# Two sums of the state-space stage on GpSimd, with VectorE's order pipelined over two half tiles

**Trace summary.** The page is one execution under the profiler, slowest core; times in us unless marked ns, Lnnn a source line. Parts: engine busy times, 40 slices in busy tenths (PEclk is TensorE's granted clock), DMA queues, the critical chain, the costliest instruction groups (busy, mean ns, idle before and its releaser), DMA issues.

```text
span 3266.8 us, 55053 instructions; the slowest of 8 cores (3250.0 to 3266.8 us)
## 1 busy us (share of the span) xinstructions
PE 2965.0 (91%) x16755; PEld 1326.7 (41%) x16755; DVE 2147.8 (66%) x3873; ACT 2468.0 (76%) x3129; POOL 441.5 (14%) x612
## 2 busy tenths in 40 slices
PE   5998777789999899989999899989999999899889
PEld 2445455333344333433343334333433334333344
DVE  3782189457854786488647874679467855786576
ACT  4455478787879887988888788888898889887552
POOL 1002000011210111011101120112100210111112
PEclk8999889899999999999999999999999999999999
DMA  8779977484945333543353425334433335232643
GB/s 227 164 198 143 192 117 144 125 193 109 177 129 168 104 110 117 173 122 107 96 172 119 117 75 190 117 91 126 156 123 113 117 119 178 59 92 94 192 116 110
DMA packets 463254, 440.45 MB, mean 135 GB/s; under 512 B 54600, under 2 KB 433624, under 8 KB 459864
## 3 DMA queue, kind: packets, MB, share of 16 engines
q1 hardware_dynamic: 411920, 402.17, 41.3%
q0 software_dynamic: 50880, 34.71, 9.1%
q10 hardware_dynamic: 168, 0.04, 0.0%
HBM read 416.95 MB, written 80.74 MB: 152 GB/s over the span
## 4 chain that ended last, share of the span: by engine, by line
PE 69%; ACT 10%; issue 8%; DVE 6%; DMA 4%; SPq 1%; POOL 1%; DVEq 0%; ACTq 0%; POOLq 0%
PE pp L1368 7%; PE pp L1269 6%; PE pp L1082 6%; PE pp L1371 6%; PE pp L1278 5%; PE pp L1353 4%; PE pp L1086 4%; PE pp L1321 4%; PE pp L1091 4%; PE pp L1220 3%; PE pp L1078 3%; PE pp L1228 3%; PE pp L1126 2%; ACT att_mem L1523 2%; PE pp L1249 2%
## 5 line engine op out<-in xcount | busy, mean ns | idle before, releaser
L1531 ACT ACTIVATE att_mem<-pp 128x1024 bf16<-128x1024 f32 (+2 forms) x576 | 548.3, 952 | 201.8 <-PE pp L1371 197.4
L1516 ACT ACTIVATE att_mem<-pp 128x1024 bf16<-128x1024 f32 (+2 forms) x576 | 547.8, 951 | 187.0 <-PE pp L1357 68.6
L1523 ACT ACTIVATE att_mem<-att_mem 128x1024 bf16<-128x1024 bf16 (+2 forms) x576 | 565.6, 982 | 0.4
L1893 DVE TENSOR_TENSOR att_mem<-att_mem 128x1024 bf16<-128x1024 bf16 (+3 forms) x512 | 337.4, 659 | 302.9 <-ACT att_mem L1523 298.7
L1269 PE MATMUL pp<-work 128*128 128x512 bf16 x1408 | 363.3, 380 | 24.4 <-DVE work L2060 15.2
L1368 PE MATMUL pp<-att_mem,ntri 128*128 128x512 bf16 (+3 forms) x1152 | 334.3, 373 | 41.3 <-ACT att_mem L1523 39.9
L1082 PE MATMUL pp<-work 128*128 128x512 bf16 x1408 | 364.4, 381 | 0.0
L2145 POOL TENSOR_TENSOR work<-work 128x512 bf16<-128x512 f32 x176 | 227.2, 1321 | 795.3 <-ACT work L1637 581.5
L1371 PE MATMUL pp<-att_mem,nones 128*128 128x512 bf16 (+2 forms) x1088 | 313.2, 370 | 0.0
L1353 PE MATMUL pp<-att_mem 64*128 64x512 bf16 (+3 forms) x1152 | 218.5, 375 | 66.1 <-ACT att_mem L1531 63.9
L2054 DVE SCALAR_TENSOR_TENSOR work<-pp,cols,work 128x511 f32<-128x511 f32 x352 | 260.7, 741 | 17.3 <-ACT work L1631 16.0
(11 more groups left out here) (268 smaller groups left out, 4834.4 us busy)
## 6 DMA issues: line engine op xcount, KB each, us to landing
work<-up_bf SPq DMA_DIRECT2D x176, 512.0 KB, 5.4
work<-x SPq DMA_DIRECT2D x64, 512.0 KB, 7.0
work<-w_in_bf SPq DMA_DIRECT2D x32, 1024.0 KB, 8.7
work<-down_bf SPq DMA_DIRECT2D x32, 1024.0 KB, 5.3
work<-w_out_bf SPq DMA_DIRECT2D x16, 1024.0 KB, 6.1
work<-xq_bf SPq DMA_DIRECT2D x16, 1024.0 KB, 7.9
work<-xo_bf SPq DMA_DIRECT2D x16, 1024.0 KB, 7.3
out<-work SPq DMA_DIRECT2D x32, 512.0 KB, 4.2
```

Of the source, the lines that this page charges most:

```text
L1516: act.activation(out=ew_sb[n % 4][:, :, c0:TT], in_=pz[:, :, c0:TT], func=AF.Exp).then_inc(*up("act_e", n))
L1523: act.activation(out=sp_sb[n % 2][:, :, c0:TT], in_=ew_sb[n % 4][:, :, c0:TT], func=AF.Ln, bias=1.0).then_inc(*up("act_sp", n))
L1531: act.activation(out=ew_sb[n % 4][:, :, c0:TT], in_=pz[:, :, c0:TT], func=AF.Exp).then_inc(*up("act_w", n))
L1893: dve.tensor_tensor(out=rn[:, :, c1:TT], in0=ro[:, :, c1:TT], in1=s_[:, :, c1:TT], op=ALU.add).then_inc(*up("dve_R", n))
```

**Timings so far.**

| what | value |
| --- | --- |
| time, median of three runs | 3276.39 us |
| the three runs | 3271.63, 3575.43, 3276.39 us |
| span of the profiled execution, slowest core | 3266.8 us |
| spans of the 8 cores | 3250.0 to 3266.8 us |
| PE busy | 2965.0 us (91%) |
| ACT busy | 2468.0 us (76%) |
| DVE busy | 2147.8 us (66%) |
| POOL busy | 441.5 us (14%) |

**Reference program.**

```python
def s5_branch(u, a_re, a_im, log_dt, b_re, b_im, c_re, c_im, d_skip, w_glu, b_glu):
    ...
    bu = jnp.einsum('gpc,bsgc->bsgp', b_bar, ug.astype(jnp.complex64))
    decay = jnp.broadcast_to(lam_bar, (1, s, SSM_GROUPS, SSM_STATE))
    _, states = lax.associative_scan(_linear_recurrence_combine, (decay, bu), axis=1)
    c_mat = lax.complex(c_re.astype(f32), c_im.astype(f32))
    y = jnp.einsum('gcp,bsgp->bsgc', c_mat, states).real
    y = y + d_skip.astype(f32).reshape(SSM_GROUPS, SSM_GROUP) * ug
    y = jax.nn.gelu(y.reshape(b, s, SSM_WIDTH)).astype(u.dtype)
    return y * jax.nn.sigmoid(y @ w_glu + b_glu)
```

**Modification.** Both large sums of rotated products, `rot`'s and `unr`'s, become operations of GpSimd (`va` and `xa`). The products of `rot` have buffers of their own (`Ar`, `Br`); the sum is written over `Ar`, which the scans read, and `Vt` is gone. `Xs` waits for the matmuls that read it on GpSimd's side. The nominal time of a half tile in the plan is 10.6 us where it was 13.0, and the `unr` of a half tile now stands one half tile later in VectorE's order, between the next half tile's `rot` and `scan`. The casts of weights are placed after `va`.

```diff
--- before.py
+++ after.py
@@ -278,30 +278,34 @@
 
 
     L = Line()
-    step = 13.0
+    P = 10.6
     for i in range(16):
         t, hf = i // 2, i % 2
-        b = 8.0 + step * i
+        b = 8.0 + P * i
+        y1 = b + P + 11.2
         if hf == 0 and t >= 2:
-            L.put(0.1 * t if t < 6 else 41.0 + 26.0 * (t - 6), "uld", t)
-        L.put(b - 4.0, "fill", "V", t, hf, 0)
-        L.put(b - 3.9, "fill", "V", t, hf, 1)
-        for part in range(3):
-            L.put(b + 1.4 * part, "rot", t, hf, part)
-            L.put(b + 7.0 + 1.5 * part, "unr", t, hf, part)
-        L.put(b + 4.4, "scan", t, hf, 0)
-        L.put(b + 5.8, "scan", t, hf, 1)
+            L.put(0.1 * t if t < 6 else 8.0 + P * (2 * (t - 6) + 2) + 13.5, "uld", t)
+        L.put(b - 3.6, "fill", "V", t, hf, 0)
+        L.put(b - 3.5, "fill", "V", t, hf, 1)
+        for part in range(2):
+            L.put(b + 1.2 * part, "rot", t, hf, part)
+            L.put(b + P + 2.5 + 1.2 * part, "unr", t, hf, part)
+        L.put(b + 1.3, "va", t, hf)
+        L.put(b + 5.0, "scan", t, hf, 0)
+        L.put(b + 6.3, "scan", t, hf, 1)
+        L.put(b + P + 4.8, "unr", t, hf, 2)
+        L.put(b + P + 4.9, "xa", t, hf)
         for y in range(2):
-            L.put(b + 12.2 + 4.2 * y, "fill", "y", t, hf, y)
-            L.put(b + 18.0 + 0.1 * y, "gelu", t, hf, y)
-            L.put(b + 18.9 + 0.3 * y, "fill", "yt", t, 2 * hf + y)
-            L.put(b + 19.0 + 0.3 * y + (2.6 if t == NT - 1 and hf else 0.0), "yc", t, 2 * hf + y)
+            L.put(b + P + 7.8 + 3.4 * y, "fill", "y", t, hf, y)
+            L.put(y1 + 1.7 + 0.1 * y, "gelu", t, hf, y)
+            L.put(y1 + 2.6 + 0.3 * y, "fill", "yt", t, 2 * hf + y)
+            L.put(y1 + 2.7 + 0.3 * y + (2.6 if t == NT - 1 and hf else 0.0), "yc", t, 2 * hf + y)
         if hf:
             for co in range(4):
-                g = b + 18.15 + (step * (1 + co // 2) + 0.15 * co if t < NT - 1 else 9.0 + 3.6 * co)
+                g = y1 + 1.85 + (P * (1 + co // 2) + 0.15 * co if t < NT - 1 else 9.0 + 3.6 * co)
                 L.put(g, "fill", "glu", t, co)
                 L.put(g + 0.05, "gt", t, co)
-                L.put(g + 3.4 + (1.4 * (co % 2) if t < NT - 1 else -1.4), "gy", t, co)
+                L.put(g + 3.0 + (1.4 * (co % 2) if t < NT - 1 else -1.0), "gy", t, co)
             L.put(g + 6.0, "osst", t)
     units = L.sorted()
     cut = 1 + [u for w, u in units].index(("fill", "y", 7, 1, 1))
@@ -467,7 +471,7 @@
     paced = []
     for u in second:
         paced.append(u)
-        if u[0] == "rot" and u[3] == 2 and (2 * u[1] + u[2]) % 2:
+        if u[0] == "va" and (2 * u[1] + u[2]) % 2:
             if 2 * u[1] + u[2] < 12:
                 paced.append(("cast", casts.pop(0), ("dve_ssm", "rot") + u[1:3]))
         if u == ("fill", "V", 6, 1, 1):
@@ -890,10 +894,11 @@
     ygT = [r2([128, 4, TT], BF16), carve(work, 32 * KB, [128, 4, TT], BF16)]
     yg = r2([128, NP, 128], BF16)
     Aw = r2([128, 2, 512], F32)
-    Vt = r2([128, 2, 512], F32)
+    Ar = r2([128, 2, 512], F32)
     Xt = r2([128, 2, 512], F32)
     Xs = r2([128, 2, 512], BF16)
     Bw = carve(work, 132 * KB, [128, 2, 512], F32)
+    Br = carve(work, 136 * KB, [128, 2, 512], F32)
     XsR, XsI = [Xs[:, i, :].rearrange("p (a k) -> p a k", k=64) for i in range(2)]
     r3 = Region(work, 132 * KB, REST)
     memKT = r3([128, 8, NMEM], BF16)
@@ -1138,7 +1143,7 @@
                 mm.then_inc(*done)
             elif k == "y":
                 t, hf, y = a
-                for w in need("pe", ("dve_ssm", "xs", t, hf)):
+                for w in need("pe", ("dve_ssm", "xd", t, hf), ("pool_ssm", "xs", t, hf)):
                     pe.wait_ge(*w)
                 for j in range(4):
                     q = 8 * hf + 4 * y + j
@@ -1909,38 +1914,37 @@
                     for w in need("dve", ("pe_f", "V", t, hf, 1)):
                         dve.wait_ge(*w)
                     if i >= 0:
-                        own("dve_ssm", "xs", i // 2, i % 2)
-                    dve.tensor_tensor(out=Aw[:, 0, :], in0=vre, in1=Cq, op=ALU.mult)
-                    dve.tensor_tensor(out=Bw[:, 0, :], in0=vim, in1=Sq, op=ALU.mult)
-                elif part == 1:
-                    dve.tensor_tensor(out=Aw[:, 1, :], in0=vim, in1=Cq, op=ALU.mult)
-                    dve.scalar_tensor_tensor(out=Bw[:, 1, :], in0=vre, scalar=-1.0, in1=Sq, op0=ALU.mult, op1=ALU.mult).then_inc(*up("dve_ssm", "rot", t, hf))
+                        own("dve_ssm", "si", i // 2, i % 2)
+                    dve.tensor_tensor(out=Ar[:, 0, :], in0=vre, in1=Cq, op=ALU.mult)
+                    dve.tensor_tensor(out=Br[:, 0, :], in0=vim, in1=Sq, op=ALU.mult)
                 else:
-                    own("dve_ssm", "rot", t, hf)
-                    dve.tensor_tensor(out=Vt, in0=Aw, in1=Bw, op=ALU.add).then_inc(*up("dve_ssm", "vt", t, hf))
+                    dve.tensor_tensor(out=Ar[:, 1, :], in0=vim, in1=Cq, op=ALU.mult)
+                    dve.scalar_tensor_tensor(out=Br[:, 1, :], in0=vre, scalar=-1.0, in1=Sq, op0=ALU.mult, op1=ALU.mult).then_inc(*up("dve_ssm", "rot", t, hf))
             elif k == "scan":
                 t, hf, part = a
                 qs = slice(8 * hf, 8 * hf + 8)
                 rz = f2(rhoz[:, qs, :])
                 if part == 0:
+                    for w in need("dve", ("pool_ssm", "va", t, hf)):
+                        dve.wait_ge(*w)
                     if t:
-                        own("dve_ssm", "xs", t - 1, hf)
+                        own("dve_ssm", "xd", t - 1, hf)
                         dve.tensor_tensor(out=Xc[:, :, qs], in0=rho8[:, qs].unsqueeze(1).to_broadcast([128, 2, 8]), in1=Xd[t % 2][:, :, qs], op=ALU.mult).then_inc(*up("dve_ssm", "c1", t, hf))
                         own("dve_ssm", "c1", t, hf)
-                        first_v = Vt.rearrange("p i (a k) -> p i a k", k=64)[:, :, :, 0]
+                        first_v = Ar.rearrange("p i (a k) -> p i a k", k=64)[:, :, :, 0]
                         dve.tensor_tensor(out=first_v, in0=first_v, in1=Xc[:, :, qs], op=ALU.add).then_inc(*up("dve_ssm", "c2", t, hf))
                         own("dve_ssm", "c2", t, hf)
-                    else:
-                        own("dve_ssm", "vt", t, hf)
-                    dve.tensor_tensor_scan(out=Xt[:, 0, :], data0=rz, data1=Vt[:, 0, :], initial=0.0, op0=ALU.mult, op1=ALU.add).then_inc(*up("dve_ssm", "sr", t, hf))
+                    dve.tensor_tensor_scan(out=Xt[:, 0, :], data0=rz, data1=Ar[:, 0, :], initial=0.0, op0=ALU.mult, op1=ALU.add).then_inc(*up("dve_ssm", "sr", t, hf))
                 else:
-                    dve.tensor_tensor_scan(out=Xt[:, 1, :], data0=rz, data1=Vt[:, 1, :], initial=0.0, op0=ALU.mult, op1=ALU.add).then_inc(*up("dve_ssm", "si", t, hf))
+                    dve.tensor_tensor_scan(out=Xt[:, 1, :], data0=rz, data1=Ar[:, 1, :], initial=0.0, op0=ALU.mult, op1=ALU.add).then_inc(*up("dve_ssm", "si", t, hf))
             elif k == "unr":
                 t, hf, part = a
                 i = 2 * t + hf - 1
                 qs = slice(8 * hf, 8 * hf + 8)
                 Cq, Sq = f2(Ctab[:, qs, :]), f2(Stab[:, qs, :])
                 if part == 0:
+                    for w in need("dve", ("pool_ssm", "xs", i // 2, i % 2) if i >= 0 else None):
+                        dve.wait_ge(*w)
                     own("dve_ssm", "sr", t, hf)
                     dve.tensor_tensor(out=Bw[:, 1, :], in0=Xt[:, 0, :], in1=Sq, op=ALU.mult)
                     own("dve_ssm", "si", t, hf)
@@ -1954,8 +1958,7 @@
                         dve.wait_ge(*w)
                     dve.tensor_copy(out=X4[:, :, :, 0], in_=Xd[t % 2][:, :, qs])
                     own("dve_ssm", "u", t, hf)
-                    dve.tensor_tensor(out=Xd[n][:, :, qs], in0=A4[:, :, :, 63], in1=B4[:, :, :, 63], op=ALU.add)
-                    dve.tensor_tensor(out=X4[:, :, :, 1:64], in0=A4[:, :, :, 0:63], in1=B4[:, :, :, 0:63], op=ALU.add).then_inc(*up("dve_ssm", "xs", t, hf))
+                    dve.tensor_tensor(out=Xd[n][:, :, qs], in0=A4[:, :, :, 63], in1=B4[:, :, :, 63], op=ALU.add).then_inc(*up("dve_ssm", "xd", t, hf))
             elif k == "gy":
                 t, co = a
                 for w in need("dve", ("act_ssm", "gt", t, co), ("act_ssm", "yc", t, co), os_name(t - 2 if t < NT - 1 else t - 1) if t >= 2 else None):
@@ -2116,6 +2119,18 @@
                     pool.wait_ge(*w)
                 src, n = chunk_source(c)
                 pool.dma_start(out=mwb[c % 8].rearrange("p (k n) -> p k n", k=n), in_=src).then_inc(*dma("mw%d" % (c % 8), c))
+            elif k == "va":
+                t, hf = a
+                for w in need("pool", ("dve_ssm", "rot", t, hf)):
+                    pool.wait_ge(*w)
+                pool.tensor_tensor(out=Ar, in0=Ar, in1=Br, op=ALU.add).then_inc(*up("pool_ssm", "va", t, hf))
+            elif k == "xa":
+                t, hf = a
+                i = 2 * t + hf - 1
```

(4 more changed lines are left out.)

**Effect.** New time over old: 1.0093, so slower.

The changed kernel takes 3301.26 us in the median of five runs, the kernel before 3276.39 us. The ratio, taken from the undisturbed runs alone, is 1.0093, with a 95% interval of 1.0078 to 1.0109: the change makes the kernel slower by 0.9%, some 30 us; the two medians lie 25 us apart. The profiled execution of the changed kernel took 3301.26 us, with a span of 3299.6 us on its slowest core.

The account below looks back on a forecast made before the run. VectorE was taken to bound the state-space stage. Steps shorter by 16 x 1.6 = 26 us, less 6 us at the stage's end, take 20 us off 3276, or 3256; predicted 3257 us, range 3238 to 3284.

Parts of the forecast that it names:

- Where the bound lies: State-space stage, about 396 to 605 us: VectorE bounds the time, busy 11.7 of the 13.1 us per half tile.
- What GpSimd needs for the sums: State-space stage: GpSimd, all but idle, needs 2.6 us per sum, 5.3 us per half tile, hidden behind VectorE's work.
- VectorE's work per half tile: State-space stage: moving two operations of 1.23 and 1.20 us takes 2.4 us away, leaving about 9.3 us.
- The step of 11.5 us: State-space half tile: TensorE and ScalarE, at 9.7 and 9.8 us, limit the step to about 11.5 us, against 13.1.
- the 26 us expected from the steps: State-space stage: 16 half tiles, each 1.6 us shorter, save 26 us.
- a denser TensorE: State-space stage: denser work could raise TensorE's granted clock, averaging 0.88, and give a little more; no size given.
- The exit of the stage: End of state-space stage: slower sums and longer pipeline cost about 3 us plus the last half tile's wait, 6 us once.
- The rival that was named: State-space stage: GpSimd and VectorE slow each other, scan and mapping back wait; step 1 us longer, 3296 us; no own chance.

**Why the prediction was wrong.**

The prediction was 3257 us, in a range of 3238 to 3284 us; measured were 3301.26 us.

Three lengths are used below, each the mean of the 8 cores in one execution. The step is the time from the first product of one half tile to that of the next; it was 12.74 us in the kernel before and 13.55 us in the changed one. The exit is the time from the first product of the last half tile to the last matmul of `y`: 21.2 and 34.3 us. The stage, 15 steps and the exit, took 212.4 and 237.6 us.

**The main cause** is that in these runs VectorE's operations with both operands in SBUF stood still while GpSimd read SBUF for a sum. In the same order, with GpSimd writing constants in place of the sums, the stage took 216.5 us, 21.1 us less than with the sums. The pipelined order adds a longer exit, 11.7 us with both sums on VectorE.

**Where the bound lies: right in part.** The prediction said that VectorE bounds the state-space stage and has 11.7 us of work in the 13.1 us of a half tile. Both kernels show VectorE as the busiest engine there. But taking work from it is worth little: with both sums on VectorE in the new order the step was 12.51 us, and with neither there and GpSimd only writing 12.16 us, 0.35 us less for 2.4 us of work.

**What GpSimd needs for the sums: about right.** It was put at 2.6 us each, 5.3 us per half tile. Undisturbed a sum took 2.35 us; the first of the two took 3.20 us in the mean, as VectorE held it up in its turn, so that the pair took 5.5 us.

**VectorE's work per half tile: the step that failed.** The prediction took 2.4 us off 11.7 us, arrived at 9.3 us, and put what GpSimd's sums do to VectorE's other operations at nothing in its sum. In the changed kernel VectorE's busy time grew instead, to 211 us in 16 half tiles, or 13.2 us each. Seven operations that were not touched (two back products, the first scan, the copy, and three small ones of 16 columns) took 116.0 us together, where they had taken 52.4 us: they gained 4.0 us in each half tile, more than the 2.4 us that was removed. They have two operands in SBUF, or are a copy from SBUF to SBUF, and wait until a GpSimd operation that reads SBUF is over. With the sums put back on VectorE in the new order the step fell from 13.55 to 12.51 us, and with GpSimd writing constants in place of the sums (2.1 us for each), behind the same waits, to 12.16 us. Over 15 steps that is 15.6 and 20.9 us. In this last kernel VectorE's work was the 9.4 us per step that the prediction had.

The Trainium skill says the same in SBUF — State Buffer, section Who interferes with whom: a VectorE instruction with two SBUF inputs contends with a GpSimd instruction that reads SBUF, not with one that only writes; and copies, which can run in a mode that uses both ports, contend with GpSimd when they do. The runs agree on the first two: a product of 0.68 us took 1.76 us in the mean with the sums, and one of 1.22 us kept its length beside constant writes. The third fits a copy of 0.2 us that took 1.01 us beside the same writes, though no trace shows which mode the copy ran in.

**It could have been read from the trace of the kernel before.** There GpSimd multiplies in the MLP while VectorE works beside it. VectorE's and GpSimd's timeline of the kernel before (core 5):

```profile
819.68 4.95 POOL L2145 TENSOR_TENSOR work<-work 128x512 bf16<-128x512 f32 x4 [16.05 <-DVE work L2050]
820.22 0.74 DVE L2054 SCALAR_TENSOR_TENSOR work<-pp,cols,work 128x511 f32<-128x511 f32 x1
...
823.41 1.51 DVE L1893 TENSOR_TENSOR att_mem<-att_mem 128x512 bf16<-128x512 bf16 x1
```

L2054, an operation of the short convolution, has an operand in PSUM and takes its usual 0.74 us beside GpSimd; L1893, a sum of the attention, has both in SBUF and takes 1.51 us, where the same sum of 512 columns takes 0.42 us in the state-space stage. The whole dense stage says the same: two of these sums of 512 columns fall beside GpSimd and take 1.50 us in the mean, the other 24 take 0.42 us at most; L2054 takes 0.74 us in the 86 cases beside GpSimd and in the 266 others. Most of VectorE's work beside GpSimd's products in the MLP has an operand in PSUM; in the state-space stage GpSimd's sums were put beside operations with both in SBUF.

**The step of 11.5 us: too low even without the hold-up.** The prediction argued that TensorE and ScalarE, with 9.7 and 9.8 us of work, would let VectorE's relief through down to 11.5 us. With GpSimd writing only, VectorE was busy 76% of the time and the step was 12.16 us. Of the 26 us expected from the steps 9 us (15 x 0.58) would have come. The small gain hoped for from a denser TensorE did not come either: its granted clock in the stage, 0.88 in the kernel before, was 0.82 in the changed one. Between 400 and 590 us it was 0.82 to 0.88 on the 8 cores of the changed kernel and 0.86 to 0.91 with the sums back on VectorE; how much of the longer step the lower clock makes was not separated.

**The exit of the stage: too small by half.** The longer pipeline was to cost 6 us once. It costs 13.1 us in the changed kernel, 11.7 us of it also with both sums on VectorE. Most of that is VectorE's order: the last mapping back stands behind the previous one and behind attention and gate work. With the order of the kernel before and the second sum on GpSimd the exit was 21.0 us, as before the change (21.2 us).

**The rival that was named came out in part.** As the strongest way to the other side the prediction named that GpSimd and VectorE slow each other, with a step longer by 1 us and 3296 us, but left it out of its sum. The step grew by 0.8 us and the time came to 3301 us. The path is not the one named, though: the rival let scans and mapping back wait for sums of 3.5 us, while in the changed kernel VectorE's own operations were stretched, and the scans waited for the first sum for only 2.6 us in the whole stage (core 2). And half of the lost time is the exit, 13.1 us, for which the rival's 20 us leave 4 us beside 16 steps of 1 us; that its 3296 us came so close is in part luck.

**In sum:** the state-space stage is 25.3 us longer (237.6 against 212.4 us): 12.2 us from longer steps, because GpSimd's sums hold up VectorE by more than they relieve it, and 13.1 us from a longer exit, 11.7 us of it with the pipelined order alone. By cause, the order alone brings 8.3 us (3.4 us gained in the steps, 11.7 us lost in the exit), and the sums on GpSimd another 17.0 us: taking them off VectorE is worth 4.1 us, and the hold-up costs 21.1 us, as far as the constant writes stand for sums without it. Without the hold-up the change would have brought no gain clear of noise either: the kernel with GpSimd only writing stands at 1.0015 (0.9985 to 1.0045) of the time before.

What stays open is what sets the step at 12.2 us once VectorE is relieved. TensorE and ScalarE wait for each other and VectorE for both there; whether the three PSUM banks or the fixed order make that loop was not tried.

**What to carry to other kernels.**

- In these runs a GpSimd sum cost VectorE nothing only beside VectorE operations with an operand in PSUM. Before moving one, write down which VectorE operations will run during those microseconds: in this stage two sums of 2.35 us took 2.4 us of work away and put 4.0 us of waiting on operations of 0.2 to 1.2 us.
- The place of the GpSimd operation is set by its waits, not by its line in the plan: started as soon as its operands are there, it may fall in front of a copy of 16 columns and hold it for 2.2 us; held back until the next half tile's first product, it made its consumer on TensorE wait (a step of 15.4 us instead of 12.7).
- A pipeline over more half tiles is paid once at its end. With 15 steps, a gain of 0.23 us per step does not pay for an exit that is 11.7 us longer.

**What was not expected of the hardware.**

It is not always GpSimd that gets in first. Five of the 16 first sums took 4.4 or 5.0 us in the changed kernel (core 2; 46 of 128 on all cores), against 2.35 us where nothing stood against them. One of them, from the timeline, in which L2126 is that sum, L1949, L1951 and L1953 are the three products that turn the previous half tile back, and L1959 is the copy of 16 columns:

```profile
601.77 0.68 DVE L1949 TENSOR_TENSOR work<-work 128x512 f32<-128x512 f32 x1
601.99 4.40 POOL L2126 TENSOR_TENSOR work<-work 128x1024 f32<-128x1024 f32 x1 [7.56 <-DVE work L1922]
602.37 0.68 DVE L1951 SCALAR_TENSOR_TENSOR work<-work 128x512 f32<-128x512 f32 x1
602.97 1.21 DVE L1953 TENSOR_TENSOR work<-work 128x1024 f32<-128x1024 f32 x1
...
605.25 1.21 DVE L1959 CAST work<-Xd 128x16 bf16<-128x16 f32 x1 [1.06 <-PE pp L1160]
```

The sum (L2126) was released 0.22 us after the product L1949 had started. In another half tile it was released 0.22 us after L1949 too (473.72 and 473.50); there it took 2.66 us and held up L1951, which took 2.84 us. Here L1951 and L1953 go through at their usual lengths and the sum ends 2.2 us after L1953, so it waited for three VectorE operations in a row. What decides between the two cases these traces do not show. The Trainium skill (SBUF — State Buffer, section Who interferes with whom) says of VectorE's two-port mode that whoever issues first gets the shared ports for the whole instruction. The trace agrees on the whole instruction: each operation waits for the end of the other's. On who comes first it does not: the sum was released 0.38 us before L1951 and 0.98 us before L1953, and both went ahead of it.
